# Router logits with the activations stationary, tokens on the rows, and half of the sum ahead of the last transposes

**Profiler page.** One profiled execution on the slowest core, in us unless ns is written; L12 is line 12 of the kernel. 1 busy time (PEld: TensorE's weight loads), 2 busy tenths in 40 slices (PEclk: granted clock), 3 DMA queues, 4 the chain that ended last, 5 costly groups with the idle time before them and its releaser, 6 DMA issues.

```text
span 1033.0 us, 15521 instructions
## 1 busy us (share of the span) xinstructions
PE 999.2 (97%) x6023; PEld 699.9 (68%) x6023; DVE 554.2 (54%) x1052; ACT 340.4 (33%) x564; POOL 76.9 (7%) x116
## 2 busy tenths in 40 slices
PE   8998999999999999999999999999999999999996
PEld 6896799989998998889965544444444444443442
DVE  7557689799989997738544522222222222222223
ACT  5645564454355464337241211111111101110111
POOL 7200110011101200100002000000000000000000
PEclk9999999999999999899999999999999999999999
DMA  8434176798889744245536899999999999999993
GB/s 297 135 111 163 69 257 232 265 349 291 292 297 355 273 169 163 86 163 214 200 154 204 346 431 428 426 427 426 428 428 428 426 427 429 428 430 427 428 423 162
DMA packets 59142, 312.15 MB, mean 302 GB/s; under 512 B 4021, under 2 KB 5402, under 8 KB 46298
## 3 DMA queue, kind: packets, MB, share of 16 engines
q1 hardware_dynamic: 51296, 284.83, 68.8%
q0 software_dynamic: 7392, 26.54, 7.2%
q10 hardware_dynamic: 410, 0.16, 0.1%
HBM read 310.47 MB, written 1.05 MB: 302 GB/s over the span
## 4 chain that ended last, share of the span: by engine, by line
PE 80%; DVE 8%; DMA 5%; issue 4%; ACT 2%; POOL 0%; DVEq 0%; SPq 0%
PE bank L1324 11%; PE bank L1351 11%; PE bank L1314 11%; PE bank L832 9%; PE bank L834 9%; PE bank L833 9%; PE bank L1260 6%; DMA ring<-in_w_up 3%; PE bank L1276 3%; PE bank L971 3%; DVE ring_r L1754 2%; DMA ring<-in_w_in 2%; DVE scratch L2015 1%; PE bank L907 1%; PE bank L939 1%
## 5 line engine op out<-in xcount | busy, mean ns | idle before, releaser
L832 PE MATMUL bank<-hT_r,ring_r 128*128 128x256 f32 x664 | 189.7, 286 | 2.6 <-DVE ring_r L1754 2.6
L834 PE MATMUL bank<-hT_r,ring_r 128*128 128x256 f32 x664 | 187.9, 283 | 0.0
L1754 DVE TENSOR_TENSOR ring_r<-ring,ring_r 128x2048 fp32r<-128x2048 f32 (+1 forms) x74 | 164.5, 2260 | 13.3 <-ACT ring_r L1428 13.0
L1428 ACT ACTIVATE ring_r<-ring 128x2048 fp32r<-128x2048 f32 (+1 forms) x74 | 136.5, 1888 | 38.9 <-DMA ring<-in_w_up 33.8
L833 PE MATMUL bank<-v_tok_r,ring_r 128*128 128x256 f32 x496 | 140.4, 283 | 0.0
L832 PEld LDWEIGHTS bank<-hT_r,ring_r 128*128 128x128 f32 x664 | 127.4, 192 | 4.1 <-issue 2.6
L834 PEld LDWEIGHTS bank<-hT_r,ring_r 128*128 128x128 f32 x664 | 127.3, 192 | 0.0
L1324 PE MATMUL bank<-eslots,scratch 128*64 128x512 f32 x512 | 114.6, 600 | 7.7 <-issue 7.7
L1351 PE MATMUL bank<-eslots,scratch 128*64 128x512 f32 x512 | 113.4, 595 | 0.7 <-ACT scratch L1648 0.7
L1314 PE MATMUL bank<-eslots,scratch 128*64 128x512 f32 x512 | 112.7, 592 | 0.0
L2239 DVE TENSOR_TENSOR scratch<-scratch,bank 128x512 f32<-128x512 f32 x16 | 11.0, 688 | 161.3 <-PE bank L1324 161.3
(11 more groups left out here) (300 smaller groups left out, 1459.9 us busy)
## 6 DMA issues: line engine op xcount, KB each, us to landing
eslots<-in_w_gate SPq DMA_DIRECT2D x32, 2048.0 KB, 27.9
eslots<-in_w_up SPq DMA_DIRECT2D x30, 2048.0 KB, 23.4
eslots<-in_w_down SPq DMA_DIRECT2D x30, 2048.0 KB, 27.1
ring<-in_w_up SPq DMA_DIRECT2D x16, 2048.0 KB, 11.5
ring<-in_w_in SPq DMA_DIRECT2D x9, 2048.0 KB, 7.9
ring<-in_w_down SPq DMA_DIRECT2D x8, 2048.0 KB, 9.4
kT<-in_w_ada POOLq DMA_DIRECT2D x24, 512.0 KB, 7.2
ring<-in_w_out SPq DMA_DIRECT2D x4, 2048.0 KB, 8.4
```

The source lines that it names most:

```text
L832: pe.matmul(dst, lhs[0], rhs[0], start=start, stop=False, **flags)
L834: return pe.matmul(dst, lhs[1], rhs[0], start=False, stop=stop, **flags)
L1428: sc.activation(hi, raw, ACT.Copy).then_inc(s_whi, 1)
L1754: last = ve.tensor_tensor(lo, raw, hi, ALU.subtract)
```

**Old kernel.**

- median of 3 runs: 1035.79 us (1034.2 to 1037.81)
- the profiled execution, its own time: 1034.67 us
- its span: 1033.0 us
- PE busy: 999.2 us (97%)
- DVE busy: 554.2 us (54%)
- ACT busy: 340.4 us (33%)
- HBM read: 310.47 MB, mean 302 GB/s over the span
- matmuls of the logits (L1212): 566.80 to 568.73 us
- first matmul of the first expert pair (L1314): at 582.12 us

**Computes.**

```python
h2 = _modulate(_rmsnorm(x, g_ffn[layer]), shift_ffn, scale_ffn).reshape(b * s, d)
...
def _hierarchical_moe(h, w_group, w_expert, w_gate, w_up, w_down):
    group_prob = jax.nn.softmax((h @ w_group).astype(jnp.float32), axis=-1)
    group = jnp.argmax(group_prob, axis=-1)
    group_gate = jnp.take_along_axis(group_prob, group[:, None], axis=1)
    exp_logits = (h @ w_expert).astype(jnp.float32).reshape(n, N_GROUPS, EXPERTS_PER_GROUP)
    exp_logits = jnp.take_along_axis(exp_logits, group[:, None, None], axis=1)[:, 0]
    top_p, top_local = lax.top_k(jax.nn.softmax(exp_logits, axis=-1), TOP_K)
    ...
    def expert_block(args):
        xb, e = args
        return (jax.nn.silu(xb @ w_gate[e]) * (xb @ w_up[e])) @ w_down[e]
```

**Change tried.** The router's product is turned around. Before, `wr` (36 columns) was the stationary operand and the 256 tokens of `hT` moved, in two halves of the array's columns, which gave logits with the tokens in the columns; two copies to `mix` and four matmuls with the identity put the halves together with the tokens on the partitions. After, each token tile's 128 columns of `hT` are stationary and the 36 columns of `wr` move, which gives the tokens on the partitions at once, in bank 4 for token tile 0 and in bank 5 for tile 1. The terms of `k` 0 to 3, for both token tiles, are issued ahead of the last turns (token tile 1, second half of the width), and those of `k` 4 to 7 behind them. One filler matmul is left out there, and another writes to another bank.

```diff
+            def logits_of_tile(t, ks):
+
+                for k in ks:
+                    if k < HALF_K:
+                        pe.wait_ge(s_hTA, k + 1)
+                    elif k < HALF_K + 2:
+                        pe.wait_ge(s_hT["moe"], k - HALF_K + 1)
+                    else:
+                        pe.wait_ge(s_hTA, k - 1)
+                    last = pe.matmul(PS[4 + t][:, 0:NL], hT[:, k, t * P:(t + 1) * P], wr[:, k, :], start=(k == 0),
+                                     stop=(k == KD - 1))
+                return last
+
             for t in range(T):
                 turn_columns(x, t, 0)
             turn_columns(x, 0, 1)
-            stay_awake(PS[5], 1)
+            pe.wait_ge(s_wr, 64)
+            for t in range(T):
+                logits_of_tile(t, range(HALF_K))
             turn_columns(x, T - 1, 1)
-
-
-            pe.wait_ge(s_wr, 64)
-            for n in range(KD // 2):
-                for half in range(2):
-                    k = 4 * (n // 2) + n % 2 + 2 * half
-                    if k < HALF_K:
-                        pe.wait_ge(s_hTA, k + 1)
-                    elif half == 0:
-                        pe.wait_ge(s_hT["moe"], n - 1)
-                    else:
-                        pe.wait_ge(s_hTA, HALF_K + n - 1)
-                    last = pe.matmul(PS[4][64 * half:64 * half + NL, 0:S], wr[:, k, :], hT[:, k, :], start=(n == 0),
-                                     stop=(n == KD // 2 - 1))
-            last.then_inc(s_lg, 1)
+            for t in range(T):
+                logits_of_tile(t, range(HALF_K, KD)).then_inc(s_lg, 1)
             pe.wait_ge(s_wshift, 1)
             pe.matmul(PS[6][:, 0:NL], ones[:, :], shift_sum, start=True, stop=True).then_inc(s_wshift, 1)
...
             back(0, 0)
-            pe.wait_ge(s_lgT, 1)
-            for t in range(T):
-                for half in range(2):
-                    last = pe.matmul(PS[5][:, t * NL:(t + 1) * NL], lgT[half][:, t * P:(t + 1) * P], ident[0:NL, 0:NL],
-                                     start=(half == 0), stop=(half == 1))
-            last.then_inc(s_lg2, 1)
             back(0, 1)
             back(1, 0)
             back(1, 1)
...
-            stay_awake(PS[4], 1)
+            stay_awake(PS[7], 1)
...
-            ve.wait_ge(s_lg, 1)
-            for half in range(2):
-                last = ve.tensor_copy(lgT[half], PS[4][64 * half:64 * half + NL, 0:S])
-            last.then_inc(s_lgT, 1)
             ve.wait_ge(s_wshift, 2)
             then(ve.tensor_copy(shift_logits, PS[6][:, 0:NL]))
-            ve.wait_ge(s_lg2, 1)
             for t in range(T):
-                last = ve.scalar_tensor_tensor(lg[:, t, :], PS[5][:, t * NL:(t + 1) * NL], root(), shift_logits,
+                ve.wait_ge(s_lg, t + 1)
+                last = ve.scalar_tensor_tensor(lg[:, t, :], PS[4 + t][:, 0:NL], root(), shift_logits,
                                                ALU.mult, ALU.add)
```

More of the change, by code:

```diff
@@ L242, in two_block_kernel @@
         NL = NGRP + NEXP
-        lgT = [mix[0:NL, 0, half * S:(half + 1) * S] for half in range(2)]
         causal, windowed = post_attn[:, 0:S], post_attn[:, S:2 * S]
@@ L363, in two_block_kernel @@
         s_lg = sem("s_lg")
-        s_lgT = sem("s_lgT")
         s_hTA = sem("s_hTA")
-        s_lg2 = sem("s_lg2")
         s_r1 = sem("s_r1")
```

**Predicted.** Bound by a chain of short TensorE and VectorE steps in routing, whose delay the DMA-full expert stage passes on one to one; 1035.8 + 0.6 = 1036.4 us, 8 times in 10 between 1034.6 and 1038.2.

**After the run.** Run time stayed within half a per cent, up by 0.27%.

The changed kernel took 1038.8 us (median of 22 runs, 1035.9 to 1042.05) beside 1036.05 us for the kernel before (median of 23 runs). The ratio is 1.0027, with a 95% interval of 1.0017 to 1.0037: slower by 2.8 us, between 1.8 and 3.8. The profiled execution took 1037.62 us, its span 1036.0 us. In the experiments' sessions three executions took 1442.55, 3574.64 and 5764.73 us; the ratios leave them out.

The account below looks back on a forecast made before the run.

Parts of the forecast that it names:

- The order: Logits ahead of the last transposes of `x`: these start 2.0 us late, VectorE's add of the logits 0.6 us late.
- The gain: Behind the logits, two copies removed: the add follows the shift sum's matmul by about 0.3 us instead of 1.58.
- TensorE's transposes back and residual matmuls, about a microsecond later, still just fit beside it: Behind the logits: this TensorE work, about a microsecond later, still fits beside the unchanged routing chain.
- The sum: Whole kernel: 1035.8 us plus 0.6 us for the later add gives 1036.4 us, 0.06% more.
- The rival way to a slower end: Ahead of the expert stage: late transposes hold up weight loads, DMA queue runs dry, 1039.5 us; chance of slower 0.05.

**Why the prediction was wrong.**

The main cause of the loss: the stretch from the last transposes to the first expert product grew from 17.58 to 19.59 us, and the expert stage behind it passed that on whole (450.88 us from there to the end before, 450.76 after). Of these 2.01 us, 1.15 come from TensorE's clock, which fell to half when the turned logits' matmuls were followed by the transposes back, and 0.86 from the order, which puts half of the logits ahead of the last transposes on an engine that works in order (the delay less what the shorter chain gave back). Both are shown by taking them away, in one trace each: with five wide filler matmuls added to the changed kernel the clock stayed up and the stretch took 18.44 us; with all turned logits moved behind the last transposes of `x` and fillers added, 17.61 us.

- **The order: right in kind, its effect a third too small.** The prediction said that the last transposes of `x` would start 2.0 us late; they started 1.89 late. It had the shift sum's matmul, behind the logits, end 1.8 us late; it ended 2.18 late (7.03 us into the stretch instead of 4.85). So VectorE's add of the logits, put 0.6 us late, was 0.87 late, and again 0.87 with the clock held. The weight loads of the narrow matmuls were priced at 0.114 us each, from the gathering matmuls; sixteen in a row behind the last transposes took 2.03 us, 0.127 each, and the second half's loads did not start until VectorE had scaled its first tile.
- **The gain: right.** The add was to follow the end of the shift sum's matmul by about 0.3 us instead of 1.58; it followed by 0.27 (572.68 and 572.95 us). These 1.31 us are why 2.18 us of delay became only 0.87.
- **The step that failed: "TensorE's transposes back and residual matmuls, about a microsecond later, still just fit beside it".** That took the pace of a TensorE at full clock, and the sum had no term for a fall of the clock. The loads of the sixteen transposes back took 2.79 us instead of 1.80, the residual matmuls took 4.19 us where they had taken 3.60, and the ranking matmul, which VectorE's chain alone would have made 0.87 us late, was 1.90 us late by TensorE's. With the clock held by fillers, the same order of work did fit: the ranking was then 0.87 us late and was released by VectorE.
- **What brought the clock down** is shown only as far as this. With the old product, whose moving operand is 256 tokens wide, the clock held in the one trace of each order, even with the filler left out. With the turned product, whose moving operand is 36 columns wide, it fell in all three traces without added fillers, in both orders, and held in both traces with them. The turned product also has wider loads (128 columns instead of 36) and does without four small matmuls with the identity, and no run separates these. It fell although the profile has TensorE busy for 6.58 of the 7.00 us before (6.74 of 7.00 in the kernel before, where it held). The Trainium skill, page "TensorE: Matmul & The Clock Gate", Part 1, lets activity release a throttle between 1.2 and 2.4 GHz; the granted clock of 0.50 and 1.00 in these traces agrees. Part 4 of that page of the Trainium skill says that transposes don't count as busy in the same way; the kernel before had the same four and sixteen transposes on either side of its logits and kept its clock, so here they were not enough by themselves. The Trainium skill's advice in the same page, section "Why this matters for your kernels", is to avoid idle gaps between bursts of matmuls; by it alone no fall was to be expected, as the longest gap between weight loads ahead of the fall was 0.60 us. It fell all the same, and the measurement decides.
- **The sum.** The prediction added 0.6 us to 1035.8. Measured were 1038.8 us, 2.8 us more (interval 1.8 to 3.8) than the kernel before, whose own median over more runs was 1036.05 and not the 1035.8 that the sum began from. The stretch has 2.01 of the 2.8 in each of two traces of the changed kernel, and 2.01 lies inside the interval. The 0.8 left can't be placed, as the part ahead of the stretch, the same program, took from 563.69 to 567.22 us in seven traces, with the clock between 20 and 40 us at 1.00 in the short ones and at 0.84 to 0.91 in the long ones.
- **The rival way to a slower end** that the prediction named, the weight loads held up by the later transposes back until the DMA queue runs dry, began and cost nothing that shows. The weight loads that wait for these transposes were issued 9.97 us into the stretch instead of 7.82. The DMA share was still 1.03 while the clock was down and 0.88 in the 3.5 us behind that, but behind the first expert product nothing was lost (450.76 us against 450.88).

One point stays open. Moving all turned logits behind the last transposes of `x`, without added fillers, gave a stretch of 18.59 us, 1.0 us over the kernel before, but a median of 1035.79 us, ratio 0.9997 (0.9984 to 1.0011). The upper end of the interval just holds that microsecond. Only one execution of it was traced, and the mean granted clock of its ten timed runs, 0.9871, is nearer to that of the kernel before (0.9875) than to that of the changed kernel (0.9859). So the clock may have fallen in only some of them; that isn't shown. Nor is it shown that the kernel before always holds it in this stretch: its one trace had a mean clock of 0.992, as high as any of its timed runs (0.984 to 0.992).

**What to carry to other kernels.**

Before swapping the operands of a small product, look at what its neighbours are. Here the same arithmetic with a moving operand of 36 columns instead of 256 kept TensorE nearly as busy in the profile (6.58 of 7.00 us instead of 6.74), and the engine was at half clock for the transposes behind it. In an engine that works in order, a term issued early is not free: the work behind it waits, and here that made the last transposes of `x` 1.89 us late. And a chain that only just fits beside the critical one has to be priced at the lower clock as well: this one cost 1.15 us more there.

**What was not expected of the hardware.**

- A TensorE that showed as busy for 94% of the time (6.58 of 7.00 us) was given half its clock; five filler matmuls of 512 columns of zeros among the same work kept it at 1.00, and the kernel with more to do was 1.15 us faster in that stretch.
- The fall came back in the same place and with the same cost in a second trace of the changed kernel: 19.59 us both times. Elsewhere falls came and went between executions of one program: between 20 and 40 us the clock was 1.00 in three of the seven traces and 0.84 to 0.91 in four.
- It also falls where TensorE shows as busy all the time: between 420 and 440 us, with PE busy for 20.00 of 20.00 us and its loads for 17.38 to 18.90, the clock was 0.76 to 0.86 in all seven traces, the kernel before among them.
- The loads of the sixteen float32 transposes back took 1.80 us at full clock (0.51 and 1.29 in the kernel before) and 3.36 us where the fall met them whole, with the turned logits all behind the last transposes of `x`.
